# Turning the gated FFN values seven blocks after an up group instead of five, in the value's banks

### What is the reference?

```python
h = rms_norm(x, g_ffn_pre[layer])
gate, up = jnp.split(h @ w_gate_up[layer], 2, axis=-1)
x = x + rms_norm((jax.nn.silu(gate) * up) @ w_down[layer], g_ffn_post[layer])
```

### Which lines change?

The tick of the turns is now set once per group: 6 for q = 0 and q = 10, 7 for the others (it was 4 for q = 0 and 5 for the others). ScalarE's and VectorE's parts follow one tick after it, as before. The transposes are written to the banks of the value (`outs[2]` and `outs[3]`) instead of those of the gate (`outs[0]` and `outs[1]`).

```diff
--- before.py
+++ after.py
@@ -125,6 +125,7 @@
         self.q = q
         self.sparing = SPARING if q else ()
         self.outs, self.sums = SETS if q in (0, 2, 5, 7, 9) else SETS[::-1]
+        self.turn = 6 if q in (0, 10) else 7
         self.tick = {}
 
 
@@ -789,9 +790,9 @@
 
             def hidden(g):
 
-                yield 4 + bool(g.q)
+                yield g.turn
                 for k in range(2):
-                    b = g.outs[k]
+                    b = g.outs[2 + k]
                     clear(b)
                     for m in range(2):
                         on.wait_ge(t_dve, (g.g, m))
@@ -1460,13 +1461,13 @@
 
             def hidden(g):
 
-                yield 5 + bool(g.q)
+                yield g.turn + 1
                 for k in range(2):
                     c = BT * g.q + 2 * k
                     on.wait_ge(crossed, ("hidden", g.q, k))
                     if g.q > 3:
                         on.wait_ge(gemm, ("half", by["down1", (3, g.q // 4 - 1)].g, 1))
-                    eng.copy(HS[:, c % 16:c % 16 + 2, 0:T], bank[g.outs[k]].rearrange("p (c t) -> p c t", c=2)).then_inc(
+                    eng.copy(HS[:, c % 16:c % 16 + 2, 0:T], bank[g.outs[2 + k]].rearrange("p (c t) -> p c t", c=2)).then_inc(
                         upper.next(("hidden1", c), ("hidden1", c + 1)), 1)
 
             def convolved(g):
@@ -2191,11 +2192,11 @@
 
             def hidden(g):
 
-                yield 5 + bool(g.q)
+                yield g.turn + 1
                 for k in range(2):
                     c = BT * g.q + 2 * k
                     on.wait_ge(upper, ("hidden1", c))
-                    tt(HS[:, c % 16:c % 16 + 2, T:2 * T], bank[g.outs[k]].rearrange("p (c t) -> p c t", c=2),
+                    tt(HS[:, c % 16:c % 16 + 2, T:2 * T], bank[g.outs[2 + k]].rearrange("p (c t) -> p c t", c=2),
                        HS[:, c % 16:c % 16 + 2, 0:T].bitcast(F32), ALU.subtract).then_inc(
                         ready.next(("hidden1", c), ("hidden1", c + 1)), 1)
 
```

### Where does the old version spend its time?

One profiled execution on the slowest core, in us unless ns is written; L12 is line 12 of the kernel. 1 busy time (PEld: TensorE's weight loads), 2 busy tenths in 40 slices (PEclk: granted clock), 3 DMA queues, 4 the chain that ended last, 5 costly groups with the idle time before them and its releaser, 6 DMA issues.

```text
span 2626.8 us, 36733 instructions
## 1 busy us (share of the span) xinstructions
PE 2599.3 (99%) x12854; PEld 2178.4 (83%) x12854; DVE 1927.0 (73%) x3513; ACT 1519.5 (58%) x2929; POOL 39.7 (2%) x56
## 2 busy tenths in 40 slices
PE   9999999999999999999999999999999999999998
PEld 7888888888887888788887888888888888888887
DVE  7877566565788578857877688776698768866875
ACT  7674555545655455545557665555666546655654
POOL 0000000000000000000003000000000000000000
PEclk9999999999999999999999999999999999999999
DMA  8444546555555665555565445545555555555554
GB/s 278 153 162 167 176 153 237 194 207 192 178 190 185 211 204 186 184 199 186 186 210 181 169 169 193 176 166 177 181 182 192 192 193 185 187 196 187 190 186 160
DMA packets 136810, 492.84 MB, mean 188 GB/s; under 512 B 15704, under 2 KB 16216, under 8 KB 135856
## 3 DMA queue, kind: packets, MB, share of 16 engines
q1 hardware_dynamic: 134064, 479.91, 54.0%
q0 software_dynamic: 2272, 10.31, 1.3%
q10 hardware_dynamic: 288, 0.26, 0.0%
HBM read 488.31 MB, written 4.21 MB: 187 GB/s over the span
## 4 chain that ended last, share of the span: by engine, by line
PE 93%; DVE 3%; DMA 1%; ACT 1%; issue 1%; SPq 0%; DVEq 0%; ACTq 0%
PE bank L702 92%; DMA raw<-in_ws_mix 1%; DVE u_t L1822 1%; DVE lo L1819 1%; DVE arena L1819 1%; PE bank L745 1%; PE bank L800 0%; ACT hi L1233 0%; ACT u_t L1449 0%; PE bank L836 0%; DVE arena L1822 0%; ACT sq_t L1338 0%; PE bank L993 0%; PE bank L964 0%; DVE arena L1826 0%
## 5 line engine op out<-in xcount | busy, mean ns | idle before, releaser
L1819 DVE TENSOR_TENSOR lo<-raw,hi 128x512 fp32r<-128x512 f32 x1784 | 1211.3, 691 | 590.4 <-ACT hi L1233 479.9
L1233 ACT CAST hi<-raw 128x512 fp32r<-128x512 f32 x1784 | 1088.3, 619 | 734.2 <-PE bank L702 710.2
L702 PE MATMUL bank<-hi,XS 128*128 128x512 f32 x2848 | 790.9, 393 | 2.1 <-ACT hi L1233 1.2
L702 PEld LDWEIGHTS bank<-hi,XS 128*128 128x128 f32 x2848 | 528.1, 188 | 114.0 <-ACT hi L1233 4.9
L702 PE MATMUL bank<-XS,hi 128*128 128x512 f32 x2224 | 613.4, 397 | 0.6 <-DVE XS L1822 0.6
L702 PE MATMUL bank<-hi,HS 128*128 128x512 f32 x1968 | 551.2, 391 | 0.0
L702 PE MATMUL bank<-lo,XS 128*128 128x512 f32 x1424 | 458.0, 390 | 0.0
L702 PEld LDWEIGHTS bank<-hi,HS 128*128 128x128 f32 x1968 | 366.7, 188 | 75.6 <-ACT hi L1233 1.3
L702 PEld LDWEIGHTS bank<-XS,hi 128*128 128x128 f32 x2224 | 380.7, 189 | 56.3 <-issue 4.0
L702 PEld LDWEIGHTS bank<-XS,lo 128*128 128x128 f32 x2224 | 341.1, 189 | 47.5
L702 PE MATMUL bank<-XS,lo 128*128 128x256 f32 x2224 | 354.2, 281 | 0.0
(11 more groups left out here) (222 smaller groups left out, 1283.7 us busy)
## 6 DMA issues: line engine op xcount, KB each, us to landing
raw<-in_ws_ffn SPq DMA_DIRECT2D x528, 512.0 KB, 3.4
raw<-in_ws_mix SPq DMA_DIRECT2D x338, 512.0 KB, 3.3
raw<-in_ws_ple SPq DMA_DIRECT2D x35, 512.0 KB, 3.3
arena<-in_gains POOLq DMA_DIRECT2D x4, 1024.0 KB, 7.1
X<-in_xt POOLq DMA_DIRECT2D x1, 2048.0 KB, 11.0
t5rows<-t5row POOLq DMA_DIRECT2D x8, 256.0 KB, 4.7
out<-arena SPq DMA_DIRECT2D x8, 256.0 KB, 3.1
X<-in_x SPq DMA_DIRECT2D x7, 256.0 KB, 5.6
```

What stands on the lines that cost most here:

```text
L702: return eng.matmul(o, l, r, start=start, stop=stop, skip_group_check=True)
L1233: eng.copy(hi[:, b % SPL, :], src).then_inc(halved.next(b), 1)
L1819: return eng.tensor_tensor(o, a, b, op)
```

### How fast was the old version?

| what | before |
|---|---|
| median of 3 runs | 2629.32 us (2627.64 to 2630.02) |
| the profiled execution: time, span | 2628.6 us, 2626.8 us |
| PE busy | 2599.3 us (99%) |
| DVE busy | 1927.0 us (73%) |
| ACT busy | 1519.5 us (58%) |
| DMA | 492.84 MB, mean 188 GB/s |
| granted clock of TensorE | 0.999 |

### Faster or slower?

Change in run time: -0.66%.

The changed kernel takes 2611.72 us (median of 4 runs, 2611.09 to 2612.05); the kernel before takes 2628.98 us beside it (4 runs, 2627.64 to 2630.02). The ratio is 0.9934, with a 95% interval of 0.9917 to 0.9952. It is faster by 17.3 us, where 13.5 were forecast, and lies 1.8 us under the forecast range. Over 18 runs taken later beside the experiments, the kernel before has a median of 2627.99 us, which makes the gain 16.3 us.

What follows compares the result with a forecast made beforehand. TensorE, busy for 99% of the span, was taken to set the gated FFN's pace; saving about 13.5 of 13.8 us of waits gave 2629.3 - 13.5 = 2615.8 us, range 2613.5 to 2620.5.

Steps and rivals of the forecast that it cites:

- the banks are free: Turns written to the value's banks, whose last reader is the product the turns wait for: should cost nothing.
- The cause and the place: Gated FFN, eleven up groups: TensorE sets the pace and waits at the turns, 13.8 us in 11 waits.
- the 1.41 us missing: Last up group: six transposes stand 1.41 us for VectorE's last product; two more blocks start turns 2.72 us later.
- about 13.5 of the 13.8 us are saved: Turns of the eleven up groups: nearly all of TensorE's recorded wait goes, 2629.3 - 13.5 = 2615.8 us.
- The remainder in the last group: Last up group's turns start 1.36 us later where 1.41 was missing, leaving perhaps 0.1 us.
- VectorE's queue: Strongest way to slower: queue is the true limit, eleven waits return at low halves, about 2633 us; slower 0.02.
- The low halves of the hidden values: Last up group: at 1338.57 before, they come about 0.5 us later and are wanted about 1341.

### Why was the prediction wrong in its size?

**What the gain is.** TensorE, which paces the gated FFN, stopped at the turns (the transposes of the gated values) of each of the eleven up groups until VectorE had finished the last product of gate and value. With the turns two blocks of weights later it finds that product ready; in the last group, where they move by one block, it finds it all but ready. From the first transpose to the next block the eleven turns took 24.85 us before and 8.97 after: 15.9 of the 16.6 us by which the profiled spans differ (2626.8 and 2610.2). With the later ticks alone, in the old banks, the kernel took 2612.1 us against 2611.7 of the whole change; with the new banks alone 2628.5 against 2628.0 before. The ticks are the cause, and the banks are free.

**The cause and the place.** The prediction named TensorE as what paces the stage, VectorE's last product as what it stopped for, and two blocks as more than the 1.41 us missing. That held. Of the six transposes that it took for the second token half, only four belong to that half; the other two follow in TensorE's order, which changes nothing in the sum. When VectorE formed that product 0.60 us earlier at the old ticks, the recorded wait fell by 0.60 us too, from 1.41 to 0.81.

**The step that failed: "about 13.5 of the 13.8 us are saved".** The saving was sized by the recorded wait alone, 13.8 us less a remainder; it measured 15.9. The wait begins at the end of the last transpose as recorded, 0.27 us after its start, but in an unbroken row the next transpose starts after 0.11 us. So a stop hides 0.16 us in the record of the transpose ahead of it. Another 0.06 lie behind it: the first transpose after a stop is recorded as 0.33 us and the next one starts 0.17 us after it, not 0.11; why, no run shows. The stretches show the same 0.21 to 0.22 us in all (2.41 against 0.79 us, with a wait of 1.41), and it can be seen in the busy time of the same 88 transposes, 13.8 us before and 11.6 after. With the turns only one block later, and not moved in the last group, the hidden part stood out: eight groups took 1.06 instead of 0.79 us with no wait written beside their transposes, and the eleven turns cost 3.5 us more than with two blocks, where the idle column accounts for 1.7.

The Trainium skill says in "TensorE: Matmul & The Clock Gate", section "Step-by-step: what each phase is for", that the end of one matmul overlaps the beginning of the next, and that one that stands alone can't hide its own. This trace agrees in the overlap: eight transposes in a row take 0.79 us to the next block, and each is recorded as 0.27 us.

**The remainder in the last group.** About 0.1 us was expected to be left where the turns move by one block only. It was 0.28 us (1.07 against 0.79), for the same reason: the stop was 1.62 us and not 1.41, and a block of 1.36 takes only so much off. The trace writes no wait beside it.

**VectorE's queue and the hidden values.** The low halves queued behind the product in the last group (four before, five after) did not hold TensorE up: after the change no wait for a low half is listed from 700 to 1420 us. A short stop may be missing from that list, but the 15.9 us of the turns and 0.70 us ahead of the first of them leave nothing of the 16.6 us for one. The low halves of the hidden values were expected about 0.5 us later in the last group; they start 10.11 us after the first block behind the group instead of 9.50, 0.61 us later. TensorE did not stop for them: its blocks go on 1.36 us apart around them (1323.10, 1324.46 and 1325.82).

**The rest of the miss.** The forecast lies 4.1 us above the measured median. 2.4 us of it are the saving (15.9 against 13.5). The base accounts for 1.3: the 2629.3 us of 3 runs that it started from, against 2628.0 over 18 later runs. The remaining 0.4 us is within the spread of the start-up: the first turn's place, freed of the moved blocks and compared with before, lay between 0.80 us earlier (the later ticks in the old banks) and 0.43 us later (the new banks at the old ticks), with nothing changed ahead of it. That these 0.4 us are start-up is likely and not shown. The range reached 2.3 us below the forecast value, too little for a term sized only from the idle column.

### What carries over to other kernels?

Where an engine that paces a stage stops inside a row of overlapping instructions, size the stop from start to start: from the first instruction of the row to the first one behind it, less the same stretch of an undisturbed row (here 2.41 - 0.79 = 1.62 us, where 1.41 were recorded as wait). The idle column was a lower bound in every run here, and a short stop was not listed at all. A step of the pacing engine that waits for a product with a steady delay can simply be booked later, as long as its result is wanted later still; check the reader's block and the buffers first, and the engine that makes the product need not become faster.

### What did the runs show of the hardware?

A stop of TensorE in a row of 128x128 transposes cost 0.21 to 0.22 us more than the wait recorded for it, whether that wait was 0.23, 0.86 or 1.41 us, and a stop of 0.27 us left no wait in its row. Undisturbed, these transposes start 0.11 us apart and are recorded as 0.27 us each; the first one behind a stop is recorded as 0.33 us. The page "Perfetto Trace Analysis" of the Trainium skill says in its section "Tensor Engine Instruction (MATMUL, LD_WEIGHTS)" that the end recorded for such an instruction is computed, from its size and a delay of the SBUF, and not observed. The trace agrees for the transpose ahead of a stop, which is recorded as 0.27 us like those in an unbroken row, though the next one starts 1.67 us after it and not 0.11. So 88 equal transposes cover 13.8 or 11.6 us of busy time, by how often their rows were broken.

A low half on VectorE recorded as 0.68 us took 0.60 us of the queue when it was moved: consecutive VectorE records overlap too, by some 0.08 us. Four low halves in a row agree, at 2.49 us and not four times 0.68.
